# First modulation blocks before the input's turns, first feed-forward weights later, output rows turned beside the last projection, in a two-layer hybrid backbone

## The chip, the cores and the metric

The kernel runs on one core of one Trainium2 chip. The metric is the device time of one execution in microseconds (us); it was run three times before the change. Engines: TensorE (PE, and PEld for its weight loads), VectorE (DVE), ScalarE (ACT), GpSimd (POOL) and SyncE (SP), which here only issues DMAs.

## The reference

Two streams of 256 tokens with 1024 features, all float32: latent tokens `x` and context tokens `ctx`. Two layers, each a half-step SwiGLU, a token mixer (layer 0: bidirectional gated DeltaNet; layer 1: differential attention) and another half-step SwiGLU, each inside a sandwich norm with a shift, a scale and a gate. Only the latent stream is returned.

```
def modulation(cvec, w, b):
    m = jax.nn.silu(cvec) @ w + b                      # 1024 x 9216 per layer
    return m.reshape(cvec.shape[0], N_SUB, 3, 1, D_MODEL).transpose(1, 2, 0, 3, 4)
def pre(x, mod_j, gain):
    shift, scale, _ = mod_j
    return rmsnorm(x, gain) * (1 + scale) + shift
def ffn_sublayer(x, mod_j, g_pre, g_post, w_in, w_out):
    h = pre(x, mod_j, g_pre)
    return x + MACARON_W * mod_j[2] * rmsnorm(swiglu(h, w_in, w_out), g_post)
```

## The kernel before

The activations stay in SBUF with features on the partitions: `xs` is the residual stream, `hs` the normed input of a sublayer and later its scaled output, both as 8 chunks of 128 features by 512 tokens (context first, then latents). Rows come from HBM as tokens by features, so TensorE turns them (a transpose against the identity `ident`) into PSUM and another engine copies them on. PSUM is one tensor `bank` of 8 banks of 128x512.

**Modulation.** Each of the 18 modulation vectors needs 8 blocks of `w_mod`, 128x1024 (512 KB) each. GpSimd asks for them (L481) into the four places of `mring`, waiting on `mod_taken` for the block four places ahead to be used up. `mod_unit` (L588) takes one block: the stationary operand is a chunk of `cond` (two columns, latent and context), the sums of a vector gather in bank 4. `mod_rows` (VectorE, L1687) copies them to `mrow`, `mod_turn` (TensorE, L600) turns them into bank 5, and `mod_columns` (VectorE, L1691) adds the bias. The first sublayer's norm needs vectors 0 and 1 (shift and scale), so 16 blocks, ahead of the first feed-forward matmul; `scales_pre` and ScalarE's `affine` (L1324) come between. The other vectors are taken between later matmuls.

**Order at the start.** The order on each engine is written out by hand. SP asks for the constants, nine small tables, the context rows, the latent rows, two tables of 8 KB, one row of 128 KB in all, and then at once for the first three units of `ffn_w_in` (`load`, L427 to L431; a unit is 1024 KB and goes to one of four ring slots; `unit_started` says when one may be overwritten). TensorE turns the tables (L576), waits for both inputs, makes 32 turns of input tiles (L585), and only then starts the 16 blocks, with the sums and the spreads of the two input norms (`pre_sum`, L641; `pre_spread`, L656) between them. VectorE copies the parameters (L1678), the turned inputs (L1681), clears bank 4 (L1684), and goes through the two norm chains (`x_sums` L1746, `pre_recip` L1751, `h_scale` L1758) before its `mod_rows` and `mod_columns` of both vectors. ScalarE makes the condition column (L1301), the squares (L1316) and the roots (L1322).

**Order at the end.** The last sublayer is a feed-forward for the latents alone. Its output projection (`out_group`, L903 to L917) has 8 groups of 22 float32 matmuls of 128x256, each of which is two instructions in the trace, into banks 0 to 3 in turn. ScalarE squares a finished group (L1622) and copies it scaled to `hs` (L1624); VectorE adds the squares (L2212). Behind the last group come `post_sum` (L632), the root (ScalarE), the reciprocal (VectorE, L1723), `post_spread` (L648), `update` (VectorE, L1733 and L1738: 4 multiplies and 4 adds of 128x512), 16 turns of `xs` (L1285), 8 copies on ScalarE (L1663) and one output DMA (L470).

```
            between_mods = {1: lambda: pre_sum(0), 2: lambda: pre_spread(0), 5: lambda: pre_sum(1), 6: lambda: pre_spread(1)}
            for i in range(MOD_FIRST):
                for k in range(KC):
                    mod_unit(i, k)
                    between_mods.get(i * KC + k, nothing)()
                mod_turn(i)
```

Of the kernel before, what the change touches and what calls it, by code (L numbers as in the profile page):

```python
# [113 lines left out]
class Steps:  # L114
# [27 lines left out]
 consts_landed rows_landed x_landed lam_landed unit_started mod_taken  # L142
# [20 lines left out]
 y_turned y_copied out_landed  # L163
# [4 lines left out]
def hybrid_backbone(nc, x, c, ctx_in, c_ctx, w_mod, b_mod, norm_pre, norm_post, ffn_w_in, ffn_w_out,  # L168
# [13 lines left out]
    with ExitStack() as ctx:  # L182
# [186 lines left out]
        y_out = flat_big[:, 0:2 * D].rearrange("p (t d) -> p t d", t=2)  # L369
# [32 lines left out]
        def _(sp):  # L402
# [16 lines left out]
            sp.dma_start(x_in[:, 0:2, :], ctx_in[0].rearrange("(t p) d -> p t d", p=P)).then_inc(S["x_landed"], 16)  # L419
            sp.dma_start(x_in[:, 2:4, :], x[0].rearrange("(t p) d -> p t d", p=P)).then_inc(S["x_landed"], 16)  # L420
            for dst, src in ((alog[:, :], gdn_A_log), (dtb[:, :], gdn_dt_bias)):
# [3 lines left out]
                         ).then_inc(S["lam_landed"], 16)  # L425

# [141 lines left out]
        def _(pe):  # L568
# [93 lines left out]

            pe.wait_ge(S["cond_ready"], 1)
            pe.wait_ge(S["x_updated"], KC)
            between_mods = {1: lambda: pre_sum(0), 2: lambda: pre_spread(0), 5: lambda: pre_sum(1), 6: lambda: pre_spread(1)}
            for i in range(MOD_FIRST):
                for k in range(KC):
                    mod_unit(i, k)
                    between_mods.get(i * KC + k, nothing)()
                mod_turn(i)  # L670

            for n, (kind, l, j) in enumerate(SUBS):
# [596 lines left out]
                else:  # L1269
                    for q in range(KC):  # L1270
                        out_group(0, q, 0, slice(0, LAT) if n > 4 else side[0])
# [3 lines left out]
                    if n == 4:  # L1275
                        pre_sum(pre_event(5, 0))
                        pre_spread(pre_event(5, 0))


            for k in range(KC):  # L1280
                pe.wait_ge(S["x_updated"], KC + 4 * 9 + k // 2 + 1)
                if k >= 4:
                    pe.wait_ge(S["y_copied"], k - 3)
# [384 lines left out]
        def _(dve):  # L1668
# [141 lines left out]
            for n, (kind, l, j) in enumerate(SUBS):  # L1810
# [418 lines left out]
                else:  # L2229
                    for q in range(1, KC):  # L2230
                        add_square(q, 0)
# [44 lines left out]
```

## Time and profile before

| | |
|---|---|
| time, median of 3 runs | 2522.67 us (2521.33 to 2525.41) |
| time of the profiled execution | 2527.08 us |
| its span, first to last instruction | 2525.4 us |
| mean granted TensorE clock | 0.979 of full speed |
| TensorE busy | 2403.7 us, 95% of the span |
| VectorE, ScalarE, GpSimd busy | 819.5, 528.6, 195.5 us |
| DMA | 275.56 MB, mean 109 GB/s |

The time is that of the whole execution on the device; the span runs from the first to the last instruction of the profiled one. Times inside the trace are counted from the span's start. The granted clock is that of TensorE, 1.0 being 2.4 GHz and 0.5 being 1.2 GHz.

### The profile page before, as it was taken

What the parts mean: (1) busy time and instruction counts of PE and PEld (TensorE: products, weight loads), DVE (VectorE), ACT (ScalarE), POOL (GpSimd) and SP (SyncE); (2) the same over time, 40 slices, a digit from 0 to 9 for tenths busy, and PEclk for the clock granted to TensorE, in tenths of its full rate; (3) what the DMA queues carried; (4) which work ended last, traced back from release to release, by engine and by line L of the source; (5) the groups of instructions that cost most, each with busy time, mean ns of one, the idle gap of its engine ahead of it and who ended that gap; (6) DMA issues with size and microseconds to landing.
All of it is one profiled execution on the core that took longest, in us unless ns stands there. A gap on an engine that the chain in (4) does not pass through costs nothing.

```text
span 2525.4 us, 31010 instructions
## 1 busy us (share of the span) xinstructions
PE 2403.7 (95%) x12335; PEld 1953.5 (77%) x12335; DVE 819.5 (32%) x1599; ACT 528.6 (21%) x1305; POOL 195.5 (8%) x268
## 2 busy tenths in 40 slices
PE   5999999999999999899999999999999999679998
PEld 3788888864556888778888888888888867458887
DVE  4333310154545777253332013333301201731001
ACT  2111110122233444331111112111101211431001
POOL 1110000001113331000011000100000000100000
PEclk7999999999999999999999999999999999989999
DMA  8544463422210000144446433423343231023462
GB/s 274 200 161 154 151 180 91 125 69 69 73 59 18 1 1 1 62 140 149 158 158 210 124 91 117 168 82 100 116 135 84 83 124 52 0 67 131 152 171 63
DMA packets 277449, 275.56 MB, mean 109 GB/s; under 512 B 6505, under 2 KB 258019, under 8 KB 277219
## 3 DMA queue, kind: packets, MB, share of 16 engines
q1 hardware_dynamic: 256611, 198.60, 25.7%
q0 software_dynamic: 20736, 75.51, 8.6%
q8 instruction: 75, 1.23, 0.2%
q14 instruction: 27, 0.22, 0.0%
HBM read 273.04 MB, written 1.05 MB: 109 GB/s over the span
## 4 chain that ended last, share of the span: by engine, by line
PE 89%; DVE 5%; ACT 2%; issue 2%; DMA 1%; SPq 0%; POOL 0%; POOLq 0%; DVEq 0%; ACTq 0%
PE bank L723 32%; PE bank L868 18%; PE bank L618 12%; PE bank L888 6%; PE bank L914 3%; PE bank L596 2%; PE bank L690 2%; PE bank L1201 2%; PE bank L1034 2%; PE bank L1045 1%; PE bank L973 1%; DMA mring<-in_w_mod 1%; ACT hs L1586 1%; DVE room L2017 1%; PE bank L1004 1%
## 5 line engine op out<-in xcount | busy, mean ns | idle before, releaser
L868 PE MATMUL bank<-big,ring 128*128 128x256 f32 x2112 | 458.8, 379 | 0.0
L868 PEld LDWEIGHTS bank<-big,ring 128*128 128x128 f32 x2112 | 400.4, 190 | 53.9
L723 PE MATMUL bank<-hs,ring 128*128 128x256 f32 x1584 | 378.4, 384 | 1.3 <-ACT hs L1332 1.3
L723 PEld LDWEIGHTS bank<-hs,ring 128*128 128x128 f32 x1584 | 300.1, 192 | 52.3 <-issue 11.3
L723 PE MATMUL bank<-room,big 128*128 128x256 f32 x1056 | 252.4, 382 | 0.1
L618 PE MATMUL bank<-hs,ring 128*128 128x512 f32 (+2 forms) x592 | 231.6, 548 | 0.0
L723 PEld LDWEIGHTS bank<-room,big 128*128 128x128 f32 x1056 | 201.8, 192 | 28.1 <-DVE room L1795 0.5
L2212 DVE TENSOR_TENSOR room<-room 128x256 f32<-128x256 f32 x70 | 29.7, 425 | 521.5 <-ACT room L1622 521.5
L618 PEld LDWEIGHTS bank<-hs,ring 128*128 128x128 f32 (+1 forms) x592 | 109.8, 188 | 107.6 <-issue 104.1
L481 POOL DMA_DIRECT2D mring<-in_w_mod x144 | 76.2, 529 | 1083.5 <-PE bank L596 1012.8
L888 PE MATMUL bank<-hs,ring 128*128 128x256 f32 x704 | 154.0, 382 | 1.6 <-ACT hs L1332 1.6
L888 PEld LDWEIGHTS bank<-hs,ring 128*128 128x128 f32 x704 | 135.0, 192 | 20.5 <-issue 1.9
L1622 ACT ACTIVATE room<-bank 128x256 f32<-128x256 f32 x80 | 30.7, 384 | 542.5 <-PE bank L868 400.2
L723 PE MATMUL bank<-room,ring 128*128 128x256 f32 x528 | 126.9, 384 | 1.5 <-ACT room L1360 1.4
L723 PEld LDWEIGHTS bank<-room,ring 128*128 128x128 f32 x528 | 100.9, 192 | 17.4 <-ACT room L1360 3.5
L1827 DVE TENSOR_TENSOR room<-room,bank 128x256 f32<-128x256 f32 x66 | 27.8, 421 | 246.8 <-ACT room L1360 246.8
L618 PE MATMUL bank<-big,ring 128*128 128x256 f32 x384 | 88.5, 393 | 2.6 <-POOL big L549 1.8
L618 PEld LDWEIGHTS bank<-big,ring 128*128 128x128 f32 x384 | 75.5, 198 | 14.6 <-POOL big L549 2.5
L596 PE MATMUL bank<-mring,cond 128*2 128x256 f32 x1152 | 75.3, 397 | 9.5 <-DMA mring<-in_w_mod 8.0
L1832 DVE TENSOR_TENSOR big<-cst,bank 128x256 f32 (+1 forms) x66 | 27.8, 421 | 171.6 <-PE bank L723 171.6
L1364 ACT ACTIVATE room<-room 128x256 f32<-128x256 f32 x66 | 27.5, 417 | 257.6 <-DVE room L1837 257.6
L1919 DVE SCALAR_TENSOR_TENSOR room<-room,prm 128x512 f32<-128x512 f32 x96 | 79.4, 827 | 3.4
(285 smaller groups left out, 2764.1 us busy)
## 6 DMA issues: line engine op xcount, KB each, us to landing
ring<-in_ffn_w_in SPq DMA_DIRECT2D x88, 1024.0 KB, 5.0
mring<-in_w_mod POOLq DMA_DIRECT2D x144, 512.0 KB, 5.7
ring<-in_ffn_w_out SPq DMA_DIRECT2D x44, 1408.0 KB, 6.9
ring<-in_gdn_w_in SPq DMA_DIRECT2D x16, 1024.0 KB, 5.5
ring<-in_diff_w_in SPq DMA_DIRECT2D x12, 1024.0 KB, 5.1
ring<-in_gdn_w_out SPq DMA_DIRECT2D x4, 1024.0 KB, 4.9
ring<-in_diff_w_out SPq DMA_DIRECT2D x4, 1024.0 KB, 4.7
cst<-in_consts SPq DMA_DIRECT2D x1, 1344.0 KB, 9.7
```

Of the source, the lines that this page charges most:

```text
L481: pool.dma_start(mring[:, k % MSLOTS, :], w_mod[l, k * P:(k + 1) * P, ds(v * D, D)]).then_inc(m_landed[k % MSLOTS], 16)
L596: last = mm(bank[32 * q:32 * q + 2, 4, 0:256], cond[:, k, :], mring[:, k % MSLOTS, q * 256:(q + 1) * 256], start=(k == 0), stop=(k == KC - 1))
L618: last = mm(bank[0:rows, r % 4, 0:cols], w[:, k, :], rhs(k), start=(k == 0), stop=(k == n_k - 1))
L690: last = mm(bank[:, g % 4, cols], w[:, k, :], hs[:, k, cols], start=(k == 0), stop=(k == KC - 1), skip_group_check=True)
L723: last = mm(bank[:, (g0 + b) % 4, 0:LAT], w[:, k, jj * P:(jj + 1) * P], rhs[:, k, :], start=start and k == 0, stop=(k == KC // 2 - 1), ski ...
L868: last = mm(bank[:, g % 4, 0:LAT], w[:, k, :], big[:, k, cols], start=(k == 0), stop=(k == FC - 1))
L888: last = mm(bank[:, (g0 + 2 * v + jj) % 4, cols], w[:, k, jj * P:(jj + 1) * P], hs[:, k, side[0]], start=(k == 0), stop=(k == KC - 1))
L914: last = mm(bank[:, g % 4, 0:LAT], w[:, k, :], big[:, k, cols], start=(k == 0), stop=(k == FC - 1))
L1034: last = mm(bank[:, d, ch[t]], m2t[g % 2][:, d, ch[t]], tt_[:, d, ch[t]], start=True, stop=True)
L1201: last = mm(bank[:, g % 4, 0:256], hs[:, k, t * P:(t + 1) * P], slot(ux, KC, 256)[:, k, :], start=(k == 0), stop=(k == KC - 1))
L1622: fn(sq[:, q % 2, side[v]] if q else ssq[:, side[v]], bank[:, g % 4, 0:LAT], ACT.Square).then_inc(S["out_squared"], 1)
L1919: last = v_.scalar_tensor_tensor(o, conv_in[:, q % 2, :, t:t + LAT], tap(t), o, ALU.mult, ALU.add)
```

## The change

At the start, SP asks for the first feed-forward weights only when four modulation blocks have been taken. The context rows get a semaphore of their own. TensorE takes blocks 0 to 3 of the first vector before any input turn, and blocks 4 to 7 between the turns, which now go in two sets of four groups: context rows, then latent rows. VectorE copies in the same order and puts `mod_rows(0)` and `mod_columns(0)` between the steps of the two norm chains. At the end, the latent residual `xs` and the scaled output `hs` are turned separately beside the last projection's groups, VectorE copies both to row tiles, and the rows are joined as `y * root + x` by one scalar_tensor_tensor for each 128 tokens; each half goes out by its own DMA. The spread, the update, ScalarE's copies and the turns at the end fall away.

```diff
@@ block.sync
-            sp.dma_start(x_in[:, 0:2, :], ctx_in[0]...).then_inc(S["x_landed"], 16)
+            sp.dma_start(x_in[:, 0:2, :], ctx_in[0]...).then_inc(S["ctx_landed"], 16)
...
+            sp.wait_ge(S["mod_taken"], MSLOTS + 4)
...
-            sp.wait_ge(S["y_copied"], KC)
-            sp.dma_start(out[0].rearrange("(t p) d -> p t d", p=P), y_out).then_inc(S["out_landed"], 16)
-            sp.wait_ge(S["out_landed"], 16)
+            for t in range(2):
+                sp.wait_ge(S["y_out_ready"], t + 1)
+                sp.dma_start(out[0, t * P:(t + 1) * P, :], x_rows[:, t, :]).then_inc(S["out_landed"], 16)
+            sp.wait_ge(S["out_landed"], 32)
@@ block.tensor
-            pe.wait_ge(S["x_landed"], 32)
-            for k in range(KC):
-                b = (5 + k) % 8
-                if k >= 3:
-                    pe.wait_ge(S["params_ready"], k - 2)
-                for t in range(NC):
-                    last = turn(bank[:, b, t * P:(t + 1) * P], x_in[:, t, k * P:(k + 1) * P], ident)
-                last.then_inc(S["x_turned"], 1)
+            def turn_x(v, jx):
+                b = (6, 7, 0, 1, 2, 3, 6, 7)[4 * (1 - v) + jx]
+                if jx == 0:
+                    pe.wait_ge(S["ctx_landed" if v else "x_landed"], 16)
+                if v == 0 and jx > 1:
+                    pe.wait_ge(S["x_updated"], jx - 1)
+                for a in range(2):
+                    for t in range(2):
+                        last = turn(bank[:, b, a * LAT + t * P:a * LAT + (t + 1) * P],
+                                    x_in[:, 2 * (1 - v) + t, (2 * jx + a) * P:(2 * jx + a + 1) * P], ident)
+                last.then_inc(S["x_turned"], 1)
...
             pe.wait_ge(S["cond_ready"], 1)
-            pe.wait_ge(S["x_updated"], KC)
-            between_mods = {1: lambda: pre_sum(0), 2: lambda: pre_spread(0), 5: lambda: pre_sum(1), 6: lambda: pre_spread(1)}
-            for i in range(MOD_FIRST):
-                for k in range(KC):
-                    mod_unit(i, k)
-                    between_mods.get(i * KC + k, nothing)()
-                mod_turn(i)
+            for k in range(MSLOTS):
+                mod_unit(0, k)
+            for v in (1, 0):
+                for jx in range(4):
+                    turn_x(v, jx)
+                    if jx % 2:
+                        mod_unit(0, MSLOTS + 2 * (1 - v) + jx // 2)
+            between_mods = {0: lambda: pre_sum(0), 2: lambda: pre_spread(0), 4: lambda: mod_turn(0), 5: lambda: pre_sum(1),
+                            6: lambda: pre_spread(1)}
+            for k in range(KC):
+                mod_unit(1, k)
+                between_mods.get(k, nothing)()
+            mod_turn(1)
...
+                    pe.wait_ge(S["x_updated"], KC + 4 * 9)
+                    for q in range(KC):
+                        out_group(0, q, 0, slice(0, LAT))
+                        if q:
+                            pe.wait_ge(S["xy_copied"], 2 * q - 1)
+                        turn_row(xs, 4, q)
+                        if q:
+                            pe.wait_ge(S["acc_freed"], go + q + 4)
+                            turn_row(hs, 5, q - 1)
+                    post_sum(post_event(n, 0))
+                    pe.wait_ge(S["acc_freed"], go + KC + 4)
+                    pe.wait_ge(S["xy_copied"], 2 * KC - 1)
+                    turn_row(hs, 5, KC - 1)
@@ block.vector
-            for v in (1, 0):
-                p = pre_event(0, v)
-                x_sums(p, (1, 2, 3))
-                pre_recip(p)
-                h_scale(p, v)
-            for i in range(MOD_FIRST):
-                mod_rows(i)
-                mod_columns(i, 0)
+            p = pre_event(0, 1)
+            copy_x(1)
+            x_sums(p, (1, 2, 3))
+            copy_x(0)
+            dve.wait_ge(S["x_updated"], KC)
+            v_.memset(lamv[:, 7:8], 0.0).then_inc(S["acc_freed"], 4)
+            mod_rows(0)
+            pre_recip(p)
+            h_scale(p, 1)
+            p = pre_event(0, 0)
+            x_sums(p, (1, 2, 3))
+            mod_columns(0, 0)
+            pre_recip(p)
+            h_scale(p, 0)
+            mod_rows(1)
+            mod_columns(1, 0)
             scales_pre(0)
...
+                    for q in range(KC):
+                        if q:
+                            add_square(q, 0)
+                        copy_row(x_rows, 4, q, 2 * q if q else 1)
+                        if q:
+                            copy_row(y_rows, 5, q - 1, 2 * q + 1)
+                    e = post_event(n, 0)
+                    copy_row(y_rows, 5, KC - 1, 2 * KC)
+                    post_recip(e)
+                    dve.wait_ge(S["post_recip"], e + 1)
+                    dve.wait_ge(S["xy_copied"], 2 * KC)
+                    for t in range(2):
+                        v_.scalar_tensor_tensor(x_rows[:, t, :], y_rows[:, t, :], rt[:, 2 + t:3 + t], x_rows[:, t, :],
+                                                ALU.mult, ALU.add).then_inc(S["y_out_ready"], 1)
```

`turn_row(src, at, k)` makes the two turns of one feature chunk of the latents into bank `at` and counts `xy_turned`; `copy_row` is VectorE's 128x256 copy of that bank into a row tile. The clearing of bank 4 moves up behind the parameter copies.

## Rows read from the trace of the kernel before

**Rows 1.** The page: the chain that ended last, by engine.

```profile
PE 89%; DVE 5%; ACT 2%; issue 2%; DMA 1%; SPq 0%; POOL 0%; POOLq 0%; DVEq 0%; ACTq 0%
```

**Rows 2.** The chain that ended last, first 110 us: start, length, what.

```profile
5.40 10.29 DMA big<-in_x
15.72 6.25 PE bank L585 x28
...
54.41 16.68 PE bank L723 x64
```

**Rows 3.** The timeline of the start: start, length, engine and line, idle before it.

```profile
1.80 2.55 POOL L481 DMA_DIRECT2D mring<-in_w_mod  x4 [1.21 <-DVE eps_col L1674]
...
7.92 66.61 SPq L430 DMA_DIRECT2D ring<-in_ffn_w_in  x5
...
10.70 0.22 ACT L1301 ACTIVATE cond<-prm 128x16 f32<-128x16 f32 x1 [8.53 <-DVE prm L1678]
...
23.83 1.04 PE L596 MATMUL bank<-mring,cond 128*2 128x256 f32 x16 [1.43 <-DVE bank L1684]
...
25.12 1.19 POOL L481 DMA_DIRECT2D mring<-in_w_mod  x2 [20.77 <-PE bank L596]
...
36.93 1.03 PE L596 MATMUL bank<-mring,cond 128*2 128x256 f32 x8
37.04 2.48 DVE L1758 TENSOR_TENSOR hs<-xs,bank 128x512 f32<-128x512 f32 x4 [1.66 <-PE bank L656]
...
39.44 0.41 DVE L1689 COPY mrow<-bank 128x256 f32<-128x256 f32 x1
...
40.52 3.76 PE L596 MATMUL bank<-mring,cond 128*2 128x256 f32 x32
...
50.83 1.03 PE L596 MATMUL bank<-mring,cond 128*2 128x256 f32 x8 [0.23 <-DMA mring<-in_w_mod]
```

**Rows 4.** Windows: length, busy time of PE, PEld, DVE, ACT, POOL, granted clock, DMA share, GB/s.

```profile
25.10:51.90 26.80, 17.91 (x138) 6.37 (x138) 8.54 (x17) 2.71 (x6) 7.91 (x15) 0.63 0.84 291
...
54.40:59.40 5.00, 4.99 (x11) 3.26 (x12) 3.99 (x4) 5.00 (x11) 0.00 (x0) 0.50 0.89 318
59.60:71.00 11.40, 11.40 (x54) 9.76 (x52) 5.01 (x7) 5.79 (x13) 0.00 (x0) 1.00 0.05 18
...
2516.00:2521.00 5.00, 4.17 (x16) 3.00 (x16) 3.17 (x6) 3.07 (x8) 0.00 (x0) 0.56 0.00 0
```

**Rows 5.** The tile mring in the first 80 us: time from issue to landing.

```profile
DMA to landing us min/median/max: 3.5/5.3/7.9
```

**Rows 6.** The chain that ended last, behind the last projection.

```profile
2512.14 0.59 PE bank L632 x4
...
2513.05 0.17 DVE rt L1723
```

**Rows 7.** The timeline of the end.

```profile
2511.20 0.39 ACT L1622 ACTIVATE room<-bank 128x256 f32<-128x256 f32 x1 [8.75 <-PE bank L914]
...
2511.62 0.42 DVE L2212 TENSOR_TENSOR room<-room 128x256 f32<-128x256 f32 x1 [9.07 <-ACT room L1622]
...
2521.01 0.39 SPq L470 DMA_DIRECT2D out<-big  x1
```

**Rows 8.** The chain, turns and short matmuls between long ones, at 88 and 1972 us.

```profile
88.66 0.11 PE bank L603
...
1972.45 0.45 PE bank L656 x4
```

**Rows 9.** Groups by form over the whole span: count, busy us, mean ns of one.

```profile
L1689 DVE COPY mrow<-bank 128x256 f32<-128x256 f32 x18 | 7.6, 424 | 29.9 <-PE bank L596 29.9
...
L1773 DVE TENSOR_TENSOR big<-ring 128x1024 f32<-128x1024 f32 x33 | 40.2, 1217 | 0.9 <-DMA ring<-in_ffn_w_in 0.9
...
L2186 DVE SCALAR_TENSOR_TENSOR room<-hs,room 128x512 f32<-128x512 f32 x16 | 12.0, 751 | 0.6
```

**Rows 10.** The timeline of TensorE in the first feed-forward.

```profile
82.28 0.61 PE L596 MATMUL bank<-mring,cond 128*2 128x256 f32 x8 [1.15 <-DMA mring<-in_w_mod]
```

More of the change, by code:

```diff
@@ L162 @@
  attn_done attn_squared attn_sum attn_root
- y_turned y_copied out_landed
+ xy_turned xy_copied y_out_ready out_landed
 """.split()
@@ L1268, in _ @@
                         chain.get(q, nothing)()
-                else:
+                elif n == 4:
                     for q in range(KC):
-                        out_group(0, q, 0, slice(0, LAT) if n > 4 else side[0])
+                        out_group(0, q, 0, side[0])
                     e = post_event(n, 0)
@@ L1274, in _, with turn_row @@
                     post_spread(e)
[L1275 to L1283, printed above, removed]
-                for t in range(2):
-                    last = turn(bank[:, k % 4, t * P:(t + 1) * P], xs[:, k, CTX + t * P:CTX + (t + 1) * P], ident)
-                last.then_inc(S["y_turned"], 1)
+                    pre_sum(pre_event(5, 0))
+                    pre_spread(pre_event(5, 0))
+                else:
+                    def turn_row(src, at, k):
+                        for t in range(2):
+                            last = turn(bank[:, at, t * P:(t + 1) * P],
+                                        src[:, k, CTX + t * P:CTX + (t + 1) * P], ident)
+                        last.then_inc(S["xy_turned"], 1)
+                    pe.wait_ge(S["x_updated"], KC + 4 * 9)
[11 more added lines that the diff above has]
+                    turn_row(hs, 5, KC - 1)
         @block.scalar
@@ L1659, in _ @@
                     affine(n + 1, 0, range(KC))
-            for k in range(KC):
-                act.wait_ge(S["y_turned"], k + 1)
-                fn(y_out[:, :, k * P:(k + 1) * P], bank[:, k % 4, 0:2 * P].rearrange("p (t f) -> p t f", t=2),
-                   ACT.Copy).then_inc(S["y_copied"], 1)
         @block.vector
@@ L1678, in _, with copy_x @@
                 v_.tensor_copy(prm[:, b, 0:rows], bank[:, b, 0:rows]).then_inc(S["params_ready"], 1)
-            for k in range(KC):
-                dve.wait_ge(S["x_turned"], k + 1)
-                v_.tensor_copy(xs[:, k, :], bank[:, (5 + k) % 8, :]).then_inc(S["x_updated"], 1)
-            dve.wait_ge(S["x_updated"], KC)
+            dve.wait_ge(S["params_ready"], len(ROWS))
             v_.memset(bank[:, 4, 0:256], 0.0).then_inc(S["m_rows_copied"], 1)
-            v_.memset(lamv[:, 7:8], 0.0).then_inc(S["acc_freed"], 4)
+            def copy_x(v):
+                for jx in range(4):
+                    dve.wait_ge(S["x_turned"], 4 * (1 - v) + jx + 1)
+                    v_.tensor_copy(xs[:, 2 * jx:2 * jx + 2, side[v]],
+                                   bank[:, (6, 7, 0, 1, 2, 3, 6, 7)[4 * (1 - v) + jx], :].rearrange("p (a t) -> p a t", a=2)
+                                   ).then_inc(S["x_updated"], 1)
             def mod_rows(i):
@@ L2228, in _, with copy_row @@
                             chain[q]()
-                else:
+                elif n == 4:
                     for q in range(1, KC):
                         add_square(q, 0)
+                else:
+                    def copy_row(dst, at, k, done):
+                        dve.wait_ge(S["xy_turned"], done)
+                        v_.tensor_copy(dst[:, :, k * P:(k + 1) * P],
+                                       bank[:, at, 0:LAT].rearrange("p (t f) -> p t f", t=2)
+                                       ).then_inc(S["xy_copied"], 1)
+                    for q in range(KC):
[9 more added lines that the diff above has]
+                    dve.wait_ge(S["xy_copied"], 2 * KC)
+                    for t in range(2):
+                        v_.scalar_tensor_tensor(x_rows[:, t, :], y_rows[:, t, :], rt[:, 2 + t:3 + t], x_rows[:, t, :],
+                                                ALU.mult, ALU.add).then_inc(S["y_out_ready"], 1)
+                    continue
                 e = post_event(n, 0)
```

9 lines of the change are left out of this document (5 added, 4 removed).

## The prediction

> **What bounds the kernel now.** I read the busy shares of the table and the page's chain first [rows 1]. TensorE is busy 95% of the span and is 89% of the chain, so nearly everywhere else the time is a count of matmuls; this change leaves that count alone except at the two ends, so only the ends can pay. The chain of the first 110 us [rows 2] shows what the start waits for: the latent rows land at 15.7, 28 of the 32 turns take 6.25 us (0.22 each), and the first feed-forward matmul starts at 54.41. The timeline of the start [rows 3] shows why it is so late. The first four modulation blocks were asked for at 1.8, and the condition column (ScalarE, L1301) was there by 10.9, but their first matmul runs at 23.83, behind the turns. GpSimd asks for block 4 only when block 0 is taken, at 25.12. There are 16 blocks; the last is taken at 50.83, and 3.6 us of copy, turns, columns, scale and first activation follow to 54.41. Between those times the DMA engines move 291 GB/s at a busy share of 0.84 [rows 4]; a fuller one moves 318 at 0.89, which is about 360 when full. The stretch also has a hole of TensorE's making: taking blocks stops from 36.93 plus one unit to 40.52, while VectorE is in h_scale for the latent side (37.04, 2.48 us) and only then copies mrow (39.44).
>
> At the other end (last part below) nothing but the tail chain runs for 14 us.
>
> **The sum's base.** The profiled execution took 2527.08 us, span 2525.4 and 1.7 around it; it lies 4.4 us (0.17%) above the median of 2522.67. I work out differences in the profiled execution and take them off the median.
>
> **Start, step by step.** Blocks 0 to 3 are now taken at once. The condition column is ready at 10.9 and the bank's memset moves up behind VectorE's parameter copies, so TensorE starts them at about 11.1. A block costs 1.04/2 = 0.52 us [rows 3]. From asking to landing takes 3.5 to 7.9 us, median 5.3 [rows 5]; the fourth was asked for by 3.8, so it is in at 9.1, at worst 11.7. Block 0 is taken at 11.6, and GpSimd asks for block 4 at about 12.4 (0.8 us later, as now 25.12 is 0.8 behind 23.83+0.52): **12.7 us earlier**. Not all of this survives.
>
> TensorE next turns the context rows (queued ahead of the latent rows, which land at 15.7; an estimate is 13), then the latent rows, with one block behind every second group. The 32 turns cost 0.22 each [rows 2], the same as now; blocks 4 to 7 cost 4 x 0.52. TensorE would wait for block 4 until 12.4+5.3 = 17.7. From there: block 4, 4 turn groups of 4 x 0.22 with blocks 5 and 6 between, and so on; two groups lie before 17.7, six behind, so 17.7 + 6 x 0.89 + 4 x 0.52 = 25.1. VectorE's copies (eight of 128x512, 0.62 each as h_scale's 2.48/4) and the context's three sums sit between; its order puts the latent copies behind the sums, and it is through at about 26. It then copies mrow for the first vector, and block 8 can start: 26.5. The two norm chains are now between the blocks of the second vector: h_scale for the context after block 10, for the latents after block 14. By this chain block 8 is asked for at 19, 9 at 21.5, 10 at 24, 11 at 26, and 12 to 15 between 27.5 and 33.2, each behind the block four places ahead of it; the last lands at 33.2+5.3 = 38.5. The first feed-forward matmul would follow 3.6 us and some 1.1 us of waiting behind the latents' h_scale later, at 43.2: a gain of 11.2 if this chain alone set the end.
>
> **The DMA engines set a later limit.** The feed-forward loads (3 x 1.05 MB) were asked for from 7.92 on and used the engines in the hole while TensorE turned. Now SP waits until four blocks are taken, about 13.3, and asks for them then, beside the blocks. Nothing else is queued behind that wait on SP but later feed-forward loads, and nobody reads the first two units before the first feed-forward matmul. From 12.4 on the engines owe about 1.1 MB of input rows and small tables, 3.15 MB of feed-forward weights and 12 x 0.524 = 6.3 MB of blocks: 10.6 MB. At the full rate of 360 GB/s that is 29.3 us, to 41.7; at the mean rate of 291 it is 36.4 us, to 48.8. I take the full rate, since both queues are fed, and 41.2, since some weights may still be on their way when the last block lands. Then the 3.6 us from there that the start takes now: the feed-forward starts at 44.8. **Start: 54.4 - 44.8 = 9.6 us gained**, ends 2.0 (52.4, mean rate) and 11.2 (chain alone).
>
> The Trainium skill (DMA: Bandwidth & Descriptors, Queues, rings and completion order) says that each DMA engine takes turns between the queue rows, a packet at a time. By that rule weights and blocks finish near each other and the start gains my 9.6; if the blocks were served first it would gain the chain's 11.2. No stretch of the rows has both queues full for long.
>
> Then the clock. The first 5 us of the feed-forward ran at granted 0.50 and the next at 1.00 [rows 4], so the wait at 1.2 GHz goes with the start; I cost it at nothing, ends -2.6 (full clock at once instead of 5.2 us at half) and +1 (the rise comes 2 us later).
>
> **End, step by step.** Now [rows 6, 7]: last projection group ends at 2511.20 (call it T); square to +0.39, VectorE's add to +0.84, sum matmuls at +0.94, reciprocal +1.85 to +2.02; then spread, eight VectorE steps, turns and copies, and the output DMA is issued at +9.81; the span ends at +14.2.
>
> After: of the 16 rows of turns (two each), 13 run in the stream before the last group ends, 7 for x and 6 for y: 26 turns. In a running stream a turn takes 0.11 us (L603, 88.66, and four matmuls of 128 columns in 0.45 [rows 8]); out of a stream 0.22 [rows 2]. I take 0.11, since these stand in a running stream: **2.9 us lost** in TensorE's path; at 0.22 it would be 5.7. The waits in front of them cost nothing: each is for copies of the previous group, which has 9.5 us to finish (VectorE's two copies at 0.42 each [rows 9] and one add; ScalarE's evacuation). Behind the last group the turns of x 7 and y 6 (0.4 us) lie beside the square and the add. VectorE then has copies x 7 and y 6, to +1.7, and y 7, which TensorE turns behind the sum matmuls: turned by +2.0, copied by +2.45. The reciprocal stands behind that: +2.45 to +2.6 instead of +2.02, so 0.6 lost. Then two scalar_tensor_tensor of 128x1024. There is no such row; 128x512 takes 0.75, tensor_tensor of 128x1024 takes 1.22 [rows 9]. Bounds: 1.22 and 2 x 0.75 = 1.50; I take 1.3. They end at +3.9 and +5.2, each followed by a DMA of half the rows. Now one DMA of 1.05 MB takes 4.4 us from issue to the span's end. The second half's DMA overlaps the first's; between 4.4 (no gain from size) and 4.4 - 0.52/0.36 = 2.9, I take 3.2. End at +5.2+0.05+3.2 = +8.5 against +14.2: 5.7 gained, less 2.9: **end 2.8 us gained**, ends -1.7 (turns 0.22, 4.4 and 1.50) and +3.3.
>
> **Sum:** 9.6 + 2.8 = 12.4 us; 2522.67 - 12.4 = 2510.3. In the profiled execution's own time 2514.7.
>
> **Rivals.**
> 1. *Shared DMA engines*: blocks move at the mean rate, 291 GB/s, because the smaller pieces of feed-forward weights mix in; the feed-forward starts at 52.4, gain 2.0, total 4.8: 2517.9. For it: the mean holds over 26.8 us [rows 4]. Against: that stretch has holes in which nothing was asked for. Chance 0.12.
> 2. *Turns at 0.22 in the projection*: loses another 2.9: total 9.5, 2513.2; with 0.4 each (no overlap with the weight load at all) 7.5 more: 2517.8. For it: the turns of [rows 2]. Against: those of [rows 8]. Chance 0.10.
> 3. *The start's gain is given back* in the first feed-forward, where TensorE waited for a block until 82.28 [rows 10]: if weights that used to be early are now late by the same time, the wait grows by what was won. Total 2.8: 2519.9. Against: units 0 to 2 are in by 41 and unit 3 was always asked for at the feed-forward's first matmul. Chance 0.06. This case also holds the change not doing what it says: if blocks 0 to 3 land only behind the input rows, the order is the old one.
> 4. *Slower*: turns cost TensorE its clock. In each of the seven visits of turns in the projection the granted clock falls and comes back only after a stretch like the 5.2 us at half clock at the first feed-forward, 2.6 us lost each, 18.2 in all: 12.4 - 18.2 = 5.8 slower, 2528.5. It decides once over 12.4+5.0 us are lost. For it: clock 0.56 from 2516 to 2521, where turns run alone [rows 4]. Against: L603's turns stand in the stream, 0.11 apart, and a visit is 0.45 us in 9.9. Chance 0.03. The Trainium skill (TensorE: Matmul & The Clock Gate, Part 4: PE-mode transpose) says that a transpose does not count as a busy TensorE in the same way; by that rule this rival is possible, and the trace's turns between matmuls show no drop.
>
> My forecast has 0.69.
>
> **Numbers.** About 0.2% (5 us) is what a measurement of this kernel can tell from no change. Range: the unknowns of the likeliest case reach from 9.6+2.6+3.3 = 15.5 gained (2507) to some 6 (2516.5); I widen the fast side to 2505.5 for run-to-run spread and the slow side to 2518.0, to take in rivals 1 and 2, leaving 3 and 4 and the far ends out. Faster by over 0.2%: 0.69, the smaller size of rival 2 (0.08) and, since its price lies on the 5 us, half of rival 1 and a little more (0.07): 0.84. Same 0.12, slower 0.04.
>
> **What would show it.** Right: block matmuls before the input turns at 11 to 13.5; block 4 asked for at about 12; feed-forward weights asked for at 13 to 14; first feed-forward matmul at 43 to 47; 26 turns among the last projection with 0.11 us spacing and its groups 9.9 apart instead of 9.5; from the last group to the span's end 8.5 us. Wrong: DMA to landing well over 8 us, groups 10.4 or more apart, granted clock under 1.00 in the projection, or new DMA waits in the first feed-forward.

## The result and the profile after

| | before | after |
|---|---|---|
| median, lowest to highest | 2525.32 us (2520.35 to 2529.87) | 2519.36 us (2513.62 to 2524.70) |
| profiled execution | 2527.08 us | 2518.24 us |
| its span | 2525.4 us | 2516.6 us |
| mean granted clock | 0.979 | 0.981 |

The ratio is 0.9974, 95% interval 0.9966 to 0.9982: the change saves 6.6 us (4.5 to 8.6); the two medians lie 6.0 us apart. The forecast was a saving of 12.4 us, to 2510.3 us with a range up to 2518.0; 2519.36 lies above that range. (The median of before is 2.65 us higher here than in the three runs on which the forecast was based, so part of that distance is the base; the saving itself is about half of the forecast.) One execution of all those below, of the one with the third feed-forward unit asked for last, took 3628.22 us at a granted clock of 0.65 and is left out of its ratio.

The timeline of the start, after (start us, duration us, engine, line, operation, destination, source, count; in brackets the idle time before, and what ended it), answers to [rows 3]:

```profile
11.50 3.59 PE L590 MATMUL bank<-mring,cond 128*2 128x256 f32 x32 [0.77 <-DVE bank L1700]
13.21 0.53 POOL L485 DMA_DIRECT2D mring<-in_w_mod  x1 [8.86 <-PE bank L590]
15.47 54.33 SPq L433 DMA_DIRECT2D ring<-in_ffn_w_in  x5
20.97 1.03 PE L590 MATMUL bank<-mring,cond 128*2 128x256 f32 x8 [4.39 <-DMA mring<-in_w_mod]
21.93 1.97 PE L666 MATMUL bank<-cst,big 128*128 128x128 f32 x8
...
35.20 1.03 PE L590 MATMUL bank<-mring,cond 128*2 128x256 f32 x8 [1.54 <-DMA mring<-in_w_mod]
36.17 1.22 PE L650 MATMUL bank<-cst,rt 128*128 128x128 f32 x4
37.43 2.48 DVE L1781 TENSOR_TENSOR hs<-xs,bank 128x512 f32<-128x512 f32 x4 [5.40 <-PE bank L650]
42.16 1.05 PE L635 MATMUL bank<-cst,room 128*128 128x1 f32 x8 [0.77 <-DVE room L1769]
45.21 1.03 PE L590 MATMUL bank<-mring,cond 128*2 128x256 f32 x8
47.71 0.42 DVE L1712 COPY mrow<-bank 128x256 f32<-128x256 f32 x1
50.18 16.16 PE L736 MATMUL bank<-hs,ring 128*128 128x256 f32 x64 [1.31 <-ACT hs L1357]
```

The reader is to see four things. The order is the new one: 32 instructions (four blocks) run at 11.50, ahead of the input turns. Block 4 is asked for at 13.21 and taken at 20.97, after 4.39 us in which TensorE did nothing. The last block (45.21) has no wait in front of it. The first feed-forward matmul starts at 50.18, against 54.41 before: 4.2 us gained where the forecast had 9.6.

The chain of waits after, from 13 to 51 us (start, duration, what), tells what stood between:

```profile
13.21 7.72 DMA mring<-in_w_mod
...
22.00 1.90 PE bank L666 x8
...
27.79 7.37 DMA mring<-in_w_mod
...
37.43 2.48 DVE hs L1781 x4
...
42.16 1.05 PE bank L635 x8
...
45.31 2.48 DVE hs L1781 x4
47.79 0.35 DVE mrow L1712
```

Two DMA waits of 7.7 and 7.4 us (blocks 4 and 10) and then, behind block 10, the two norm chains one after the other.

The windows of after (stretch, length, busy us with instructions of PE, PEld, DVE, ACT, POOL, then granted clock, DMA busy share, GB/s), beside [rows 4]:

```profile
11.50:15.00 3.50, 3.50 (x32) 1.02 (x32) 0.00 (x0) 1.01 (x1) 1.14 (x3) 1.00 1.00 401
15.00:18.50 3.50, 1.58 (x12) 1.31 (x8) 1.29 (x2) 1.23 (x2) 0.97 (x2) 1.00 0.59 81
20.00:26.00 6.00, 5.03 (x30) 2.99 (x31) 2.64 (x4) 1.26 (x2) 0.99 (x2) 0.50 1.05 392
20.00:40.00 20.00, 14.73 (x110) 7.14 (x110) 8.93 (x17) 3.08 (x6) 4.22 (x8) 0.67 1.05 386
76.66:86.69 10.03, 10.03 (x53) 8.19 (x54) 6.38 (x10) 0.80 (x2) 0.92 (x2) 1.00 0.65 244
2485.00:2495.00 10.00, 10.00 (x50) 8.83 (x49) 1.09 (x3) 0.75 (x2) 0.00 (x0) 1.00 0.00 0
```

From 20 to 40 us the DMA engines move 386 GB/s, more than the 360 of the forecast. From 15.0 to 18.5 they move 81 GB/s at a busy share of 0.59, while block 4, asked for at 13.21, is under way. And from 20 to 26, behind the wait for it, the granted clock is 0.50, and the first eight turn matmuls there (21.93) take 1.97 us.

The end after, timeline, beside [rows 7]:

```profile
2508.28 0.38 ACT L1647 ACTIVATE room<-bank 128x256 f32<-128x256 f32 x1 [9.19 <-PE bank L927]
2509.22 0.58 PE L626 MATMUL bank<-cst,room 128*128 128x1 f32 x4 [0.54 <-ACT room L1647]
2510.72 0.15 DVE L1746 RECIPROCAL rt<-rt 128x2 f32<-128x2 f32 x1
2510.91 2.48 DVE L2283 SCALAR_TENSOR_TENSOR big<-big,rt 128x1024 f32<-128x1024 f32 x2
2512.23 1.56 SPq L474 DMA_DIRECT2D out<-big  x2
```

and the chain in the last projection, after, beside [rows 6]:

```profile
2438.91 0.22 PE bank L1295 x2
...
2498.31 0.44 PE bank L1295 x4
2498.74 9.50 PE bank L927 x44
2508.24 0.44 PE bank L1295 x4
```

From the last group's end (2508.28) to the span's end (2516.6) are 8.3 us, against 14.2 before; the forecast had 8.5. A visit of four turn matmuls takes 0.44 us in a period of 9.94, at clock 1.00 (the window from 2485 to 2495). Seven visits stand ahead of the last group's end, the first of two turns (0.22 us) and six of four: 26 turns, 2.9 us, as forecast.

In the profiled pair the account is: 4.2 us at the first feed-forward matmul; 3.1 more within that feed-forward (below); 2.9 lost to the turns and 5.9 won behind the last group. That makes 10.3 of the spans' 8.8; the 1.5 us between were lost somewhere in the unchanged 2400 us, and single executions of one kernel lie up to 10 us apart, so nothing is read into them.

### The profile page after: what moved, and what is told of

It is laid out like the page before. It is cut to its first block, busy times and chain, and to the rows that moved or that the text cites. A ratio compares the mean times of both kernels' runs of the same rounds, so it can differ in the third digit from the quotient of the medians.

```text
span 2516.6 us, 31035 instructions
## 1 busy us (share of the span) xinstructions
PE 2400.7 (95%) x12347; PEld 1955.1 (78%) x12347; DVE 823.2 (33%) x1609; ACT 525.3 (21%) x1297; POOL 195.2 (8%) x268
## 4 chain that ended last, share of the span: by engine, by line
PE 89%; DVE 5%; ACT 2%; issue 2%; DMA 1%; SPq 0%; POOL 0%; DVEq 0%; POOLq 0%; ACTq 0%
PE bank L736 32%; PE bank L881 18%; PE bank L612 12%; PE bank L901 6%; PE bank L927 3%; PE bank L590 2%; PE bank L703 2%; PE bank L1214 2%; PE bank L1047 2%; PE bank L1058 1%; PE bank L986 1%; DMA mring<-in_w_mod 1%; ACT hs L1611 1%; DVE room L2048 1%; PE bank L1017 1%
## 5 line engine op out<-in xcount | busy, mean ns | idle before, releaser
L736 PEld LDWEIGHTS bank<-hs,ring 128*128 128x128 f32 x1584 | 299.1, 191 | 51.5 <-issue 11.3
L590 PE MATMUL bank<-mring,cond 128*2 128x256 f32 x1152 | 75.4, 397 | 11.3 <-DMA mring<-in_w_mod 9.3
```

Source lines behind the costliest of these rows:

```text
L590: last = mm(bank[32 * q:32 * q + 2, 4, 0:256], cond[:, k, :], mring[:, k % MSLOTS, q * 256:(q + 1) * 256], start=(k == 0), stop=(k == KC - 1))
L736: last = mm(bank[:, (g0 + b) % 4, 0:LAT], w[:, k, jj * P:(jj + 1) * P], rhs[:, k, :], start=start and k == 0, stop=(k == KC // 2 - 1), ski ...
```

## The experiments

"First FF matmul" is the time of the first feed-forward matmul in the trace. Kernels with the same start have it within 0.6 us of each other (54.41 and 54.83; 50.18 and 50.75; 43.91 and 44.48), so it tells the starts apart far better than the times do. It comes from one profiled execution of each kernel, and differences under 0.6 us are not read. In every kernel of this section the saving in time agrees, within its interval, with the trace's gain at that matmul, plus 3.0 us where the new end is in.

| kernel | median us | ratio, 95% | first FF matmul | block 4 taken |
|---|---|---|---|---|
| changed kernel | 2519.36 | 0.9974 (0.9966 to 0.9982) | 50.18 | 20.97 |
| new end alone | 2524.01 | 0.9994 (0.9985 to 1.0004) | 54.83 | |
| new start alone | 2521.97 | 0.9984 (0.9975 to 0.9993) | 50.75 | 21.64 |
| weights at once | 2519.58 | 0.9975 (0.9962 to 0.9989) | 53.66 | 24.46 |
| weights after 8 blocks | 2518.76 | 0.9973 (0.9963 to 0.9984) | 50.98 | 21.45 |
| norms one block earlier | 2516.08 | 0.9961 (0.9947 to 0.9976) | 48.75 | 21.20 |
| small tables later | 2511.33 | 0.9943 (0.9924 to 0.9962) | 45.34 | 17.45 |
| ... in the kernel before | 2525.24 | 0.9999 (0.9988 to 1.0011) | 53.81 | |
| tables and norms | 2510.42 | 0.9939 (0.9921 to 0.9956) | 43.91 | 17.24 |

### The two ends, one at a time

The kernel before with the new end:

```diff
-            sp.wait_ge(S["y_copied"], KC)
-            sp.dma_start(out[0].rearrange("(t p) d -> p t d", p=P), y_out)...
+            for t in range(2):
+                sp.wait_ge(S["y_out_ready"], t + 1)
+                sp.dma_start(out[0, t * P:(t + 1) * P, :], x_rows[:, t, :])...
...
+                        turn_row(xs, 4, q)
...
+                            turn_row(hs, 5, q - 1)
```

> The kernel before with the change's end alone; the start is the old one. From the two traces: between the end of the last projection group and the span's end 14.2 us become 8.3, and 28 turns at 0.11 us stand in the stream ahead of it, so about 2.8 us faster than before (0.1%), the first feed-forward matmul at 54.4 as before. The rival (the turns in the stream also cost the clock or the groups' weight loads): 0 or slower.

The ratio is 0.9994, a saving of 1.5 us with an interval from 3.8 saved to 1.0 lost: it fits the 2.8 us of the forecast (and the 3.0 of the trace), and by itself it doesn't tell them from nothing. The trace does: the last group ends at 2516.94 in a span of 2525.2, 8.3 us from the end as in the changed kernel.

The reverse, the new start with the old end:

```diff
-                        turn_row(xs, 4, q)
...
+            sp.wait_ge(S["y_copied"], KC)
+            sp.dma_start(out[0].rearrange("(t p) d -> p t d", p=P), y_out)...
```

> The change's start with the end of the kernel before. By the traces the start is worth 4.2 us at the first feed-forward matmul (50.2 instead of 54.4) and up to 1.4 more where the first feed-forward waits for a block; the end is worth 2.8. If the two parts add up: 4 to 6 us faster than before (ratio 0.9978 to 0.9984). If the end carries nothing: the whole change's 0.9974.

0.9984, 4.0 us saved. With the 1.5 us of the other half that makes 5.5 of the whole change's 6.6: the two parts add, within their intervals.

### Is it the feed-forward weights?

The first theory for the late start was that the weights and the blocks share the DMA engines. First, SP doesn't wait at all:

```diff
-            sp.wait_ge(S["mod_taken"], MSLOTS + 4)
```

> The changed kernel without SP's wait: the feed-forward weights are asked for at 8 us again, ahead of modulation blocks 4 to 7. Theory A (the DMA engines' total work between 13 and 46 us sets the start): the same bytes in another order, first feed-forward matmul within 1 us of 50.2. Theory B (the blocks' landing behind the weights sets it, through block 10 that the first norm chain stands behind): blocks 4 to 7 come later than now, first feed-forward matmul at 51.5 or later.

Block 4 is taken at 24.46, 3.5 us later than in the changed kernel, and the feed-forward starts 3.5 us later. So SP's wait is worth 3.5 us at the start: that part of the change does what it says, and theory A of the expectation, that the order of the same bytes makes no difference, falls. (The time, 0.9975, doesn't show it; the interval of 3 us to either side leaves room for it.) Then the opposite, the weights only behind eight blocks:

```diff
-            sp.wait_ge(S["mod_taken"], MSLOTS + 4)
+            sp.wait_ge(S["mod_taken"], MSLOTS + 8)
```

> The changed kernel with SP's wait for 8 blocks taken instead of 4: the weights are asked for at about 28 us. Theory B: blocks 4 to 10 have the engines alone, land in about 5 instead of 7.5 us, block 10 at about 31 instead of 35.2, and the first feed-forward matmul comes 3 to 4 us earlier, near 46.5. Theory A: the total is the same, within 1 us of 50.2 (or later, if the weights are then late for VectorE's weight sums).

The timeline of the start with the weights after eight blocks:

```profile
21.45 1.03 PE L590 MATMUL bank<-mring,cond 128*2 128x256 f32 x8 [5.02 <-DMA mring<-in_w_mod]
...
31.94 1.04 PE L590 MATMUL bank<-mring,cond 128*2 128x256 f32 x16
37.20 1.03 PE L590 MATMUL bank<-mring,cond 128*2 128x256 f32 x8 [3.58 <-DMA mring<-in_w_mod]
```

With no weights asked for until then, block 4 is taken at 21.45 all the same, as late as ever. So in the changed kernel the weights don't delay block 4, and theory B falls for it: B had the feed-forward start near 46.5. Blocks 9 and 10 come earlier (31.94; block 10 was at 35.20), and block 11 then waits 3.58 us beside the weights: what is moved off one block lands on the next, and the feed-forward starts at 50.98. Once the weights stand behind block 4, moving them further back gains nothing; what holds block 4 itself is something else.

### How much is the order of the norm chains?

```diff
-            between_mods = {0: lambda: pre_sum(0), 2: lambda: pre_spread(0), 4: lambda: mod_turn(0), 5: lambda: pre_sum(1),
-                            6: lambda: pre_spread(1)}
+            between_mods = {0: lambda: pre_sum(0), 1: lambda: pre_spread(0), 3: lambda: mod_turn(0), 4: lambda: pre_sum(1),
+                            5: lambda: pre_spread(1)}
```

> The changed kernel with the first spread behind block 9 instead of 10, and the vector's turn, the second sum and the second spread one block earlier too. Theory C (the chain of norm steps behind block 10, spread, 2.5 us of h_scale, sums, second sum, second spread, h_scale, mrow, sets the start, and the last block has long landed): first feed-forward matmul 2 to 2.5 us earlier, near 48. Theory A (the engines' work sets it): within 0.7 us of 50.2, with TensorE waiting for block 15 instead.

The feed-forward starts at 48.75, 1.4 us earlier, and the last block now has a wait of 0.21 us in front of it. The norm chain behind block 10 was a bound of its own, with the DMA engines 1.4 us behind it: between the two expectations, and less than the 5.4 us in question.

### What holds block 4: the three small tables

[rows 4] begin at 25.1 and don't show the stretch from 15 us on. Here it is, in the kernel before:

```profile
15.00:18.50 3.50, 2.77 (x13) 2.78 (x14) 1.38 (x2) 0.04 (x1) 0.00 (x0) 1.00 0.43 66
```

66 GB/s at a busy share of 0.43, though three units of weights were asked for and not landed. The same stretch in the kernel with the weights after eight blocks, where no weights were asked for at all:

```profile
15.00:18.50 3.50, 1.43 (x12) 1.19 (x8) 1.29 (x2) 1.23 (x2) 0.93 (x2) 1.00 0.59 95
```

So the hole needs no weights. The DMA view of the changed kernel from 14.5 to 18.5 shows what the engines did (packets and bytes of all queues, then by queue; q0 is GpSimd's, with the blocks, q1 SP's):

```profile
DMA packets 491, 0.43 MB, mean 107 GB/s; under 512 B 312, under 2 KB 417, under 8 KB 491
...
q1 hardware_dynamic: 457, 0.29, 50.3%
q0 software_dynamic: 34, 0.14, 11.5%
```

312 of 491 packets are under 512 bytes. The two tables of 8 KB, each of which puts one 64-byte row on all 128 partitions, are 256 such pieces (with the three moved away, below, 47 are left of the 312); behind them comes the 128 KB row in pieces of 1 KB. SP had asked for these three at 5.9 to 6.9, behind the inputs, and they landed only 10.2, 11.3 and 12.8 us later, the last at 19.7, 1.2 us ahead of block 4. No instruction of the first 80 us reads them. The blocks moved 0.14 MB in those 4 us. The experiment asks for the three behind the first feed-forward's input weights:

```diff
-            for dst, src in ((alog[:, :], gdn_A_log), (dtb[:, :], gdn_dt_bias)):
-                sp.dma_start(dst, ...to_broadcast([P, 2 * HEADS]))...
-            sp.dma_start(lam_row[:, :], ...to_broadcast([P, 4 * HALF]))...
...
                     if n == 0:
+                        for dst, src in ((alog[:, :], gdn_A_log), (dtb[:, :], gdn_dt_bias)):
+                            sp.dma_start(dst, ...to_broadcast([P, 2 * HEADS]))...
+                        sp.dma_start(lam_row[:, :], ...to_broadcast([P, 4 * HALF]))...
                         sp.wait_ge(S["act2_done"], FC)
```

> The changed kernel with the three small broadcast loads (alog, dtb, lam_row; 144 KB in all, first read in the second sublayer) moved from behind the input rows to the point in the first feed-forward where SP loads the constants. Theory D (these many small pieces hold the engines from 15 to 18.5 us, at 81 GB/s, just when block 4 has been asked for): the hole goes, block 4 is taken at about 18 instead of 20.97, and the first feed-forward matmul comes 2.5 to 3 us earlier, near 47.5. Rival (block 4's 7.7 us are GpSimd's own way from asking to landing): block 4 at 21 as before, start within 0.7 us of 50.2.

The same DMA view, with the tables later:

```profile
DMA packets 353, 1.25 MB, mean 313 GB/s; under 512 B 47, under 2 KB 47, under 8 KB 353
...
q0 software_dynamic: 315, 1.16, 89.0%
```

the windows of that kernel,

```profile
15.00:18.50 3.50, 3.48 (x27) 1.99 (x20) 1.38 (x2) 0.93 (x2) 1.08 (x3) 1.00 0.97 325
20.00:26.00 6.00, 3.63 (x40) 1.82 (x38) 4.97 (x10) 0.87 (x2) 1.58 (x3) 1.00 1.05 392
```

and its timeline:

```profile
17.45 0.80 PE L590 MATMUL bank<-mring,cond 128*2 128x256 f32 x8
18.19 1.09 PE L666 MATMUL bank<-cst,big 128*128 128x128 f32 x8
...
45.34 16.16 PE L736 MATMUL bank<-hs,ring 128*128 128x256 f32 x64 [1.31 <-ACT hs L1357]
```

The blocks move 1.16 MB in the same 4 us instead of 0.14. Block 4 is taken at 17.45 with no wait in front of it (the forecast had 17.7), TensorE's clock stays at 1.00 from 20 to 26, eight turns take 1.09 us instead of 1.97, and the feed-forward starts at 45.34 (the forecast had 44.8). That is 4.8 us earlier than in the changed kernel, and more than the 2.5 to 3 expected. Of it, 3.5 us are block 4 itself (20.97 to 17.45). Another 1.9 come between blocks 4 and 7, which took 7.1 us after and 5.2 here, at the granted clock of 1.00 instead of 0.50; and 0.6 are lost again behind block 7. The time follows: 0.9943, 14.4 us saved (9.6 to 19.1).

Is it a gain of its own, without the new start? The same edit in the kernel before:

> The same move in the kernel before, as a control. There no block is asked for between 4 and 25 us, so by theory D the hole only delays feed-forward weights that nobody waits for: first feed-forward matmul within 0.7 us of 54.4, time within noise of before. If it is faster here by as much as in e5, the hole is not tied to the blocks asked for earlier.

0.9999, and the first feed-forward matmul is at 53.81, 0.6 earlier, which kernels with the same start show too. With the old order TensorE had input turns to do in those microseconds and no block was wanted. The tables cost nothing until the change moved a wait on top of them.

Which of the three? Once only the 128 KB row moved, once only the two 8 KB tables:

> The changed kernel with only lam_row (128 pieces of 1 KB, all from one row of HBM) moved behind the first feed-forward's activations. If the hole comes with any load that sends the same HBM bytes to 128 partitions, it shrinks by about a third to a half (three such loads, lam_row landed 2.3 us after dtb): first feed-forward matmul near 48.5. If only the 64-byte pieces of alog and dtb hold the engines: as the changed kernel, 50.2.

> The changed kernel with only alog and dtb (128 pieces of 64 bytes each) moved. If the 64-byte pieces are the cause: nearly all of e5's gain, first feed-forward matmul at 45.3 to 46. If each broadcast costs its share: near 47.

| moved | block 4 taken | first FF matmul | ratio, 95% |
|---|---|---|---|
| the row | 19.14 | 49.55 | 0.9956 (0.9939 to 0.9973) |
| the tables | 18.45 | 48.86 | 0.9958 (0.9943 to 0.9974) |
| all three | 17.45 | 45.34 | 0.9943 (0.9924 to 0.9962) |

The windows of the two, the row moved first, then the tables, tell which load makes the hole:

```profile
15.00:18.50 3.50, 1.79 (x8) 1.44 (x8) 1.38 (x2) 1.26 (x2) 0.82 (x2) 1.00 0.58 185
15.00:18.50 3.50, 0.85 (x12) 0.62 (x14) 1.29 (x2) 1.23 (x2) 0.72 (x2) 0.93 0.98 327
```

With the two tables of 64-byte pieces moved and the row kept, the hole is gone (327 GB/s at 0.98, as with all three moved). With the tables kept and the row moved, it is still there in part (185 at 0.58). So the hole is above all that of the tables. Whether it comes from the size of their pieces, or from 128 pieces that read the same 64 bytes, no run tells.

Yet filling the hole is not enough for the whole gain. Each move alone lets block 4 in 1.8 to 2.5 us earlier, but the feed-forward starts only 0.6 and 1.3 us earlier, the first no more than kernels with the same start differ. The rest is given back in a wait for block 8: 3.28 us in both kernels, in front of the matmuls at 29.32 and 28.37, where block 8 was 8.8 and 8.2 us under way. Together the two moves give 4.8. Neither expectation had this (48.5 or 50.2 for the row, 45.3 to 47 for the tables), and why they don't add stays open.

### The best version, and what didn't help

Small tables later and the norms one block earlier, together:

```diff
+            between_mods = {0: lambda: pre_sum(0), 1: lambda: pre_spread(0), 3: lambda: mod_turn(0), 4: lambda: pre_sum(1),
+                            5: lambda: pre_spread(1)}
...
                     if n == 0:
+                        for dst, src in ((alog[:, :], gdn_A_log), (dtb[:, :], gdn_dt_bias)):
+                            ...
```

> e5 and e4 together. If the engines' work and the chain of norm steps both lie on the path, one behind the other, the gains add up in part: first feed-forward matmul near 46 (50.2 less 2.7 less 1.4), 2515 us or less. If only the engines count: near 47.5, as e5 alone.

The feed-forward starts at 43.91, and 0.9939 is 15.4 us saved (11.1 to 19.9): with the next one the fastest kernel here, although its times alone can't be told from those with only the tables moved. On top of it, the third feed-forward unit asked for only behind twelve blocks:

```diff
                         for r in range(4):
+                            if n == 0 and r == 2:
+                                sp.wait_ge(S["mod_taken"], MSLOTS + 12)
                             load(w_in, u + it * 4 + r, ...)
```

> e7, and the third feed-forward unit (1.05 MB, first read some 3.5 us into the feed-forward) asked for only when 12 blocks are taken. Theory A (all bytes asked for ahead of the last block count): up to 1.05 MB less in front of it, 2.7 us at 386 GB/s, first feed-forward matmul at 43.5 to 45, unless TensorE then waits for the unit. Rival (the chain of norm steps and half-clock matmuls is all that is left): as e7 within 0.7 us.

44.30 and 0.9938 (0.9918 to 0.9958): nothing gained, so the bytes of that unit don't set this start. And at the end, the reciprocal ahead of the last row's copy on VectorE:

```diff
-                    copy_row(y_rows, 5, KC - 1, 2 * KC)
                     post_recip(e)
+                    copy_row(y_rows, 5, KC - 1, 2 * KC)
```

> e7 with VectorE's reciprocal ahead of the last copy of y instead of behind it. The root is there at about +1.85 from the last group's end, the last turn at +2.1, so the reciprocal fits ahead: the first scalar_tensor_tensor 0.1 to 0.2 us earlier, nothing that the times can tell; the time again as e7 (ratio 0.994). If the start theory is right, both keep 13 to 15 us over before.

The timeline of its end:

```profile
2501.42 0.38 ACT L1647 ACTIVATE room<-bank 128x256 f32<-128x256 f32 x1 [9.19 <-PE bank L927]
2503.27 0.17 DVE L1746 RECIPROCAL rt<-rt 128x2 f32<-128x2 f32 x1 [0.34 <-ACT rt L1332]
2504.06 2.48 DVE L2283 SCALAR_TENSOR_TENSOR big<-big,rt 128x1024 f32<-128x1024 f32 x2
```

The reciprocal starts 1.85 us behind the last group instead of 2.44, but the joining step starts 2.64 behind it, as before (2510.91 less 2508.28 is 2.63): it needs the copy as well as the reciprocal, and their order doesn't matter (the expectation had 0.1 to 0.2 us gained). The time, 0.9942 (0.9927 to 0.9957), and the first feed-forward matmul, 44.48, are as without this edit. The 0.6 us that the forecast charged to the reciprocal belong to the copy.

## Why the prediction was right and wrong

**Start, 9.6 us forecast, 4.2 measured at the first feed-forward matmul: the step that failed.** Its landing time and its block time were mis-sized, and the limit was put in the wrong place.

- *Landing of block 4: 5.3 us taken, 7.7 measured.* The step took the median of [rows 5], which are loads at other times; it took its rate from 25.1 on [rows 4], and not from the microseconds into which block 4's request would now fall. The forecast's own list of owed bytes had "small tables" in it, as bytes: 0.14 MB, under half a microsecond at full rate. What they cost is not in their bytes: with them away, the first feed-forward matmul is 4.8 us earlier, of the 5.4 that were missing. This is the main cause.
- *Landing of the later blocks: 5.3 us taken, too little as well.* Over the first 80 us the median is 6.4 and the longest 10.0, against 5.3 and 7.9 in [rows 5]; that is the forecast's own sign of being wrong, "well over 8 us". With the tables away the median is still 6.4, so this part is not theirs.
- *Blocks 0 to 3: 0.52 us each taken, 0.9 measured* (3.59 for four). The forecast used the two blocks at 23.83; [rows 3] also had four in 3.76 at 40.52. Block 4 was asked for at 13.21 instead of 12.4: 0.4 of this from a block's length, 0.4 because TensorE began at 11.50 and not 11.1. At 40.52 the granted clock was 0.50. From 11.50 to 15.00 the profile's row has it at 1.00, so why these four blocks took as long as those isn't shown. The turns behind the wait took 0.22 to 0.25 us each at 0.50, and the forecast had taken 0.22.
- *What sets the end of the start.* The forecast said the DMA engines' total. At 386 GB/s they were faster than the 360 taken, and the last block (45.21) wasn't waited for. What set the end was block 10, asked for at 27.79 and landing 7.4 us later, and then two norm chains of 15 us (35.20 to 50.18). The forecast's "chain alone", 43.2, ran over the same blocks but ended on the last block's landing. Against it block 10 was asked for 3.8 us late (27.79 for 24), 3.3 of which are block 4's, and took 2.1 us longer to land; and the way from there took 15.0 us instead of 13.9 (29.3 to 43.2). That is the 7.0 us between 43.2 and 50.18. How much of the last 1.1 us is half clock wasn't worked out.
- *The order and SP's wait* were right: blocks ahead of the turns, block 4 asked for behind block 0, weights asked for at 15.47, 2 us later than expected, and 3.5 us lost without that wait.

That the kernel with the tables moved comes so near the forecast (block 4 at 17.45 for 17.7, the start at 45.34 for 44.8) is luck in both numbers. Block 4 was asked for there at 13.64, not 12.4, and was in within 3.8 us, not 5.3. And its last block (40.60) had no wait in front of it: the chain there goes through blocks 9 and 13, 7.0 and 6.9 us under way, and the second norm chain, not through the engines' total.

The Trainium skill (DMA: Bandwidth & Descriptors, Rules for kernel authors) says to coalesce many small transfers, as most of what is paid under 64 KB is overhead. The trace agrees that such transfers cost more than their bytes: two tables of 8 KB are most of 312 small packets in 4 us, and taking them out of the way lets block 4 in 2.5 us earlier. The same page (Queues, rings and completion order) has each engine take turns between the queue rows, a packet at a time; here the blocks' queue had 34 of 491 packets from 14.5 to 18.5 us, with block 4 asked for at 13.21. So equal turns by count of the profile's packets are not what the trace shows; whether the blocks' queue had packets ready all that time, and what it waited for, isn't seen.

**Clock at the start, costed at nothing.** The first 5 us of the first feed-forward ran at granted 0.66 instead of 0.50 [rows 4], so some of the 2.6 us that was an end of the range came in. Behind it there is a difference which the forecast didn't have: the stretch behind the last block wait takes 11.71 us before and 10.03 after. In the windows before,

```profile
82.28:93.99 11.71, 11.71 (x52) 9.31 (x52) 6.38 (x10) 0.80 (x2) 0.58 (x2) 0.85 0.51 201
```

the same work ran at granted 0.85, against 1.00 after. That is 1.7 of the 3.1 us won within the first feed-forward. It is no property of the change: with the new start alone, and with tables and norms together, the stretch takes 11.7 us again, and the kernel with the reciprocal first, which has the start of the latter, takes 10.03.

**End, 2.8 us forecast, 3.0 measured** (5.9 less 2.9). The 26 turns in the stream at 0.11 us, the period of 9.9, the joining step (1.3 taken; 2.48 for two, so 1.24) and the half-size output DMA (3.2 taken: from 2513.4, where the second step ends, to 2516.6) all came out near what was put.

**The rivals.**

1. *Shared DMA engines at the mean rate*: refuted as put, since the rate was 386 GB/s. Its gain, 4.8, is nearer to the measured 6.6 than the forecast's 12.4, and for another reason: that is luck too.
2. *Turns at 0.22 in the projection*: refuted, 0.11 each.
3. *The gain given back in the first feed-forward*: refuted. In the profiled pair the wait of [rows 10] ends at 76.66 instead of 82.28, so 5.6 us are left where 4.2 came in.

```profile
76.66 0.61 PE L590 MATMUL bank<-mring,cond 128*2 128x256 f32 x8 [1.15 <-DMA mring<-in_w_mod]
```

4. *Turns cost the clock*: refuted, 1.00 from 2485 to 2495 with a visit in it. The Trainium skill's rule that spoke for it (TensorE: Matmul & The Clock Gate, Part 4: PE-mode transpose: a transpose doesn't count as a busy TensorE in the same way) isn't tested by visits as short as 0.44 us in 9.94.

## What to carry to other kernels

Before moving work ahead to start loads earlier, look at what the DMA engines do in just the stretch where the first of those loads will fall: here a low rate at a middling busy share was a queue of small broadcast loads, and whoever waited there next paid for it, though it had cost nothing before. Loads that nobody needs yet belong behind the ones that somebody waits for, however few their bytes. And when TensorE comes out of a wait at half clock, the work behind it takes longer too (7.1 us instead of 5.2 between blocks 4 and 7), so the durations used for it must be those of that clock. A number that comes out near its forecast is no proof of the path: the kernel with the tables moved came within 0.6 us of the forecast start by another.

## What the runs showed of the hardware

- With two broadcasts of a 64-byte row to 128 partitions and one of a 1 KB row under way, 144 KB in all, the DMA engines moved 66 to 95 GB/s for 3.5 us; without them the same stretch ran at 325 GB/s, without the two of 64 bytes at 327, without the one of 1 KB at 185.
- Removing a DMA wait of 4.4 us gained 4.8 at the first feed-forward matmul; the granted clock from 20 to 26 us was 0.50 with the wait and 1.00 without.
- With blocks and weights both asked for, a block of 512 KB took a median of 6.4 us from asking to landing and up to 10.0 (changed kernel, first 80 us).
- With both queues fed the engines moved 386 GB/s over 20 us (20 to 40).
- Four turns of 128x128 float32 between matmuls took 0.44 us, once in 9.94 us, at granted clock 1.00.
- A stretch of some 10 us behind block waits in the first feed-forward ran at granted 1.00 in some kernels' profiled executions and at 0.85 in others, 1.7 us apart. What decides it wasn't found.
